# Three products per source block, ordered by piece of tokens instead of by product

**Trace summary.** How to read it: one execution, slowest core, us unless ns; L and a number is a source line. 1 busy time by engine, 2 the same in 40 slices (tenths; PEclk the granted TensorE clock), 3 DMA queues, 4 the chain that set the end, 5 groups by cost and what they waited for, 6 DMA issues and landing times.

```text
span 2911.7 us, 50175 instructions
## 1 busy us (share of the span) xinstructions
PE 2833.3 (97%) x19603; PEld 2507.7 (86%) x19603; DVE 1842.7 (63%) x2725; ACT 1128.2 (39%) x1937; POOL 490.3 (17%) x526
## 2 busy tenths in 40 slices
PE   8999899999999999999999999999999999999998
PEld 8997699999999889989887777888888787888886
DVE  7874777756665666857576665444578777644444
ACT  4345644322244765322244333222243564432223
POOL 4411214200012443400010001000034322100001
PEclk9999999999999999999999999999999999999999
DMA  3321012223232111322333322233332200133322
GB/s 136 94 94 52 23 59 88 90 92 94 88 104 87 51 57 61 100 94 88 95 107 105 97 89 87 94 97 98 94 96 97 67 16 2 52 94 96 99 94 87
DMA packets 71088, 241.19 MB, mean 83 GB/s; under 512 B 8336, under 2 KB 13456, under 8 KB 70928
## 3 DMA queue, kind: packets, MB, share of 16 engines
q1 hardware_dynamic: 69648, 234.75, 25.5%
q0 software_dynamic: 1280, 4.20, 0.5%
HBM read 231.51 MB, written 2.10 MB: 80 GB/s over the span
## 4 chain that ended last, share of the span: by engine, by line
PE 73%; DVE 14%; ACT 5%; issue 5%; POOL 3%; DVEq 1%; DMA 0%; SPq 0%; ACTq 0%; POOLq 0%
PE ps L282 45%; PE ps L311 19%; DVE conv_acc L358 4%; DVE conv_in L345 1%; DVE conv_acc L355 1%; DVE w_low L241 1%; POOL sb_run L1821 1%; POOL sb_run L1820 1%; ACT sb_log L1605 1%; ACT sb_log L1608 1%; PE ps L1939 1%; PE ps L1972 1%; POOL sb_softplus L1809 1%; ACT x_hi L372 1%; PE ps L2352 1%
## 5 line engine op out<-in xcount | busy, mean ns | idle before, releaser
L282 PE MATMUL ps<-x_hi,w_high 128*128 128x264 f32 (+2 forms) x2712 | 698.4, 316 | 16.3 <-DVE x_lo L377 12.2
L282 PE MATMUL ps<-x_hi,w_low 128*128 128x264 f32 (+2 forms) x2712 | 693.2, 314 | 0.0
L282 PE MATMUL ps<-x_lo,w_high 128*128 128x264 f32 (+2 forms) x2712 | 692.7, 314 | 0.0
L236 ACT ACTIVATE w_high<-w_raw 128x1024 fp32r<-128x1024 f32 x426 | 447.3, 1051 | 402.4 <-DMA w_raw<-in_slabs 402.2
L241 DVE TENSOR_TENSOR w_low<-w_raw,w_high 128x1024 fp32r<-128x1024 f32 x346 | 434.7, 1256 | 190.3 <-ACT w_high L236 189.9
L282 PEld LDWEIGHTS ps<-x_hi,w_high 128*128 128x128 f32 x2712 | 445.2, 189 | 53.7 <-issue 11.1
L282 PEld LDWEIGHTS ps<-x_lo,w_high 128*128 128x128 f32 x2712 | 445.2, 189 | 30.5 <-issue 1.0
L282 PEld LDWEIGHTS ps<-x_hi,w_low 128*128 128x128 f32 x2712 | 445.2, 189 | 30.4
L358 DVE SCALAR_TENSOR_TENSOR conv_acc<-conv_in,par,conv_acc 128x528 f32<-128x528 f32 (+1 forms) x320 | 362.9, 1134 | 46.7 <-DVE conv_acc L355 3.7
L461 POOL TENSOR_TENSOR sqa<-sqa,rvar 128x512 f32<-128x512 f32 (+2 forms) x31 | 42.1, 1360 | 1336.8 <-ACT rvar L453 1335.5
L393 DVE TENSOR_TENSOR h<-ps,h 128x512 f32<-128x512 f32 (+1 forms) x120 | 83.3, 694 | 283.2 <-PE ps L282 192.7
(11 more groups left out here) (467 smaller groups left out, 4419.4 us busy)
## 6 DMA issues: line engine op xcount, KB each, us to landing
w_raw<-in_slabs SPq DMA_DIRECT2D x426, 512.0 KB, 3.5
rel_bias<-in_rel POOLq DMA_DIRECT2D x16, 256.0 KB, 2.9
h<-in_x SPq DMA_DIRECT2D x4, 528.0 KB, 6.8
out_y<-h SPq DMA_DIRECT2D x8, 256.0 KB, 2.1
sb_q_swap<-mix_x SPq DMA_DIRECT2D x16, 100.0 KB, 2.2
rel_k_swap<-mix_x SPq DMA_DIRECT2D x16, 96.0 KB, 2.8
mix_b<-mix_x SPq DMA_DIRECT2D x16, 64.0 KB, 2.1
rel_q_swap<-mix_x SPq DMA_DIRECT2D x16, 64.0 KB, 2.2
```

The lines of the kernel that those rows point to most:

```text
L236: act.activation(w_high[:, n % RING, :], w_raw[:, n % RING, :], ACT.Copy).then_inc(S("w_hi"), 1)
L282: mm = pe.matmul(ps[:, 2 * tslot + k, 0:n], w, a[:, kb, c:c + n], start=first, stop=fin)
```

**Timings so far.**

| what | value |
|---|---|
| median of 3 runs | 2909.47 us (2909.36 to 2911.56) |
| the profiled execution | 2913.45 us, span 2911.7 us |
| PE (matmuls) busy | 2833.3 us, 97% |
| PEld (weight loads) busy | 2507.7 us, 86% |
| DVE / ACT / POOL busy | 63% / 39% / 17% |
| mean granted clock of TensorE | 0.991 |
| matmuls / weight loads in all | 19603 / 19603 |
| matmuls with a 264-token piece | L282 3,696 (3 x 1232), L311 3,360 (3 x 480, 3 x 384, 3 x 256) |
| matmuls with a 258-token piece | L282 2,112 (3 x 704), L311 384 (3 x 128) |

**Reference program.**

```python
def _conv_ffn(u, w_up, conv_w, conv_b, w_down):
    h = _causal_dwconv(u @ w_up, conv_w, conv_b)
    g, val = jnp.split(h, 2, axis=-1)
    return (jax.nn.silu(g) * val) @ w_down
...
z, xbc, dt_raw = jnp.split(u @ w_in, [...], axis=-1)      # first mixer
kv = _rmsnorm(h, kv_norm) @ w_kv                          # second mixer
q = (_rmsnorm(h, sb_norm[j]) @ sb_w_q[j])
...
return jnp.square(jax.nn.relu(h @ w_up)) @ w_down         # MLP of the last two layers, 512 tokens
```

**Change tried.** In `gemm` and `blocks_pe` the two inner loops change places. With one piece (512 tokens) the order of the instructions stays as it was. With two pieces it was, by weights, tokens and piece: high-high 0, high-high 1, high-low 0, high-low 1, low-high 0, low-high 1; it is now the three of piece 0 and then the three of piece 1. The last matmul of a tile is the same one.

```diff
                     end = kg == kgs - 1 and b == blocks - 1
-                    for w, a, first, fin in ((wh, hi, kb == 0, False), (wh, lo, False, False), (wl, hi, False, end)):
-                        for k, (c, n) in enumerate(halves(T)):
+                    for k, (c, n) in enumerate(halves(T)):
+                        for w, a, first, fin in ((wh, hi, kb == 0, False), (wh, lo, False, False), (wl, hi, False, end)):
                             mm = pe.matmul(ps[:, 2 * tslot + k, 0:n], w, a[:, kb, c:c + n], start=first, stop=fin)
                 mm.then_inc(S("slab_done"), 1)
...
-                for w, a, first, fin in ((wh, hi, start and b == b0, False), (wh, lo, False, False),
-                                         (wl, hi, False, stop and b == b1 - 1)):
-                    for k, (c, n) in enumerate(halves(T)):
+                for k, (c, n) in enumerate(halves(T)):
+                    for w, a, first, fin in ((wh, hi, start and b == b0, False), (wh, lo, False, False),
+                                             (wl, hi, False, stop and b == b1 - 1)):
                         mm = pe.matmul(ps[:, bank + k, 0:n], w, a[:, kb, c:c + n], start=first, stop=fin)
             return mm
```

**Effect.** Run time stayed within half a per cent, up by 0.23%.

| | before | after |
|---|---|---|
| median (10 runs each, side by side) | 2909.84 us (2908.03 to 2914.55) | 2916.80 us (2915.21 to 2918.57) |
| ratio, 95% interval | | 1.0023 (1.0016 to 1.0031) |
| span of the profiled execution | 2911.7 us | 2913.4 us |

The change made the kernel slower by 7.0 us, 0.23%. So the times are taken from the runs, and the traces are read piece by piece.

What follows compares the result with a forecast made beforehand. The prediction took TensorE's gapless matmul stream as the bound where the change acts. Lost weight sharing counted as zero and the small bank difference as nothing, so the sum was zero: 2910 us, range 2898 to 2940.

Steps and rivals of the forecast that it cites:

- its sum: Whole kernel: reordering six matmuls per source block changes the time by zero, leaving 2910 us; within 0.2% given 0.50.
- The path: Where the change acts, TensorE bounds the kernel: chain 73% PE, long products without gaps; no instruction, wait or signal changed.
- Shared weights: Reordered matmuls: each has its own 0.19 us weight load, hidden behind matmuls, so losing shared weights costs nothing.
- The rival: Three products into one bank cost 13.4 ns: 7,056 matmuls lose 3.7 ns, 2,496 lose 1.5, 30 us; slower over 0.2%: 0.35.
- The step that failed: 9.7, 11.9 and 13.4 ns beyond the columns at 264, 258, 512: small difference, perhaps no bank effect, counted as zero.
- the term for the order in which tokens are read: Reordered two-piece matmuls: the prediction states no separate term for token order; its whole sum is zero.
- The prediction's own remark that 0.6 ns a matmul already moves the time by 0.2%: Over 9,552 matmuls, one nanosecond each is 9.6 us, 0.33%; a hidden 0.6 ns leaves the band of no change.

**Why the prediction was right in its range and wrong in its sum.**

The prediction said 2910 us, with 2898 to 2940 as the range, 0.50 for a change within 0.2% and 0.35 for one slower by more; the kernel took 2916.8 us, 0.23% more (0.16 to 0.31%, so the border of 0.2% lies inside the interval). That the range held is luck: its upper end, 2940 us, came from a cost of the PSUM bank that the runs did not find.

**The main cause.** In all stages but one the new order makes each 264-column matmul start 121.67 ns after the one before it instead of 120.0 ns, because three products in a row now read the same piece of tokens. The two pieces of 528 tokens start 1,056 bytes apart, half a 64-byte step off a multiple of 64 bytes; read in turn, the starts alternate between on and off such a multiple, and that is the faster pattern. Shown from both sides: with the tokens alone put back into the old order the kernel took 2910.23 us, 0.9997 of before; with the new order kept and every other read shifted by 32 bytes the pace was 120.0 ns (a single run); with the old order kept and the second piece moved onto a multiple of 64 bytes it was 123.33 ns and 2926.66 us (a single run, beside 2906.86 us of before).

**The sum.** In five unbroken 264-column stretches of the chain (3,312 matmuls) the change added 5.5 us, 1.66 ns each. In two 258-column stretches (1,344 matmuls) it took away 0.8 us. Added up over the whole of both traces, the distances between starts that are under 160 ns in both grow by 10.0 us for 264 columns (6,935 of them) and shrink by 1.4 us for 258 (2,459); the longer distances behind matmuls of these forms, which hold the waits, shrink by another 1.4 us. That is 7.2 us, beside the 7.0 us of the medians. The rest of this pair of traces is 5.5 us shorter after the change, 3.0 us of it in one stage without a reordered matmul; what the other 2.5 us are is not shown. All 7,056 matmuls of 264 columns at 1.67 ns would be 11.8 us: the 10.0 us fall short of that mainly because the output product of the first mixer (768 of them) kept its pace, 121.48 ns before and 121.52 after.

**The path was read rightly.** The prediction took the matmul stream as the bound, with no instruction, wait or signal changed. The chain is 74% PE after and 73% before, and the one large wait of these stages (for the low tokens) is 12.3 us against 12.2.

**Shared weights were rightly given no value.** The prediction argued that each matmul loads its weights anyway, hidden behind another. With the old sequence of weights under the new order of tokens the kernel stayed at 2917.51 us and 121.66 ns.

**The rival had the right direction and the wrong cause.** It charged the three results in a row to one PSUM bank, from the 13.4 ns that a matmul of the 512-column stages takes beyond its columns (226.7 - 512 / 2.4), and came to 2940 us. With the banks alone put back in turn the pace stayed at 121.67 ns and the time at 2916.94 us: the bank costs nothing here. The 512-column stages read from a multiple of 64 bytes every time; the kernel with both 264-column pieces on such a multiple also left 13.3 ns beyond its columns (123.33 - 264 / 2.4). So the figure was real, but what it fits is where a read starts and not the bank; at 512 columns the start was not varied.

**The step that failed.** The prediction found 9.7, 11.9 and 13.4 ns beyond the columns at 264, 258 and 512 columns, set the difference aside, "since 258 and 264 columns take the same time", and made the sum zero. It took equal times as a sign that the stream had one pace whatever was read. They were two paces that happened to meet: after the change the same forms are 2.8 ns apart (121.67 and 118.9). What failed was the term for the order in which tokens are read, which was set to zero without being looked at; it measured +1.67 ns a matmul of 264 columns and -0.55 ns one of 258. The prediction's own remark that 0.6 ns a matmul already moves the time by 0.2% was a warning of the right size.

**The pace from the columns alone.** The unbroken pace at 264 columns was 120.0 to 123.33 ns, at a mean granted clock of 0.99, and changed with the order and the start alone. The Trainium skill, in "TensorE: Matmul & The Clock Gate", section "Back-to-back issue gap", gives for a single matmul in isolation the columns over 2.4 plus 2.5 ns, by which 264 columns would take 112.5 ns (an estimate), and says that in a stream of weight loads and matmuls both set the spacing. The traces lie 7.5 to 10.8 ns above that formula.
With 200 columns of tokens the pace stopped falling at 112.0 ns. The same page of the Trainium skill, section "LDWEIGHTS (loading the stationary operand)", gives for a weight load its columns over 1.2, 107 ns for 128 (an estimate by that formula). The 112.0 ns are near that, but no run here changed the weight load, so that it is this floor is not shown.

**What stays open.** Why alternating starts are cheaper is not shown, only that they are, and not in every stage: the output product of the first mixer, whose starts alternate too but whose low tokens lie in rows of 2,112 bytes beside rows of 2,304 for the high ones, ran at 121.48 ns in the old order. Whether the unequal rows are the reason was not tried. Only starts 0 and 32 bytes off a multiple of 64 were compared at 264 columns, and 264-column reads that all start 32 bytes off were not run. The 258-column stages were slower in exactly the three kernels that read the tokens in the old order (119.45 against 118.9 ns), where three reads in six go on where the one before stopped; that this is the reason was not tried by itself.

**What to carry to other kernels.**

Where TensorE's stream is the bound and runs without gaps, the pace of a matmul is not only its columns: read it over hundreds of them (a row of the chain in order of time, its us over its count) and compare forms by what they read, byte offset included, before an order is called free. Pieces that do not start on a multiple of 64 bytes are not worse as such: here, at 264 columns, they were 3.3 ns a matmul better than pieces that all do, if they took turns with pieces that do. At 258 columns, with the second piece 8 bytes off, the old turns were 0.55 ns worse than the new order, so the order is to be measured for each form. With thousands of matmuls a few nanoseconds each are microseconds; the sequence of weights and of banks cost nothing in this kernel.

**What the runs showed of the hardware that had not been expected.**

- The distance between two matmuls of 264 columns depended on where successive reads of tokens start: 120.0 ns with starts on and off a multiple of 64 bytes in turn, 121.67 ns with three on and three off, 123.33 ns with all on. These are steps of 1.67 ns each. In the one stage with high and low tokens in rows of unequal length it was 121.48, 121.52 and 122.44 ns.
- It depended on neither the sequence of PSUM banks (121.67 ns with banks in turn or not) nor that of the weights (121.66 ns with two or four changes in six).
- In the one run with 200 columns, matmuls still started 112.0 ns apart, far above their columns (83 ns at 0.417 ns each), while 258 columns took 118.9 ns.
